# Transposes placed later behind a down projection, and split weight sums in the sample layers

### What does this kernel compute?

```python
def layer(x, ...):
    h = rmsnorm(x, g_pre_mix)
    z = h @ w_in                      # 1024 -> 4608
    ...
    x = x + rmsnorm(m @ w_out, g_post_mix)
    f = jnp.square(jax.nn.relu(rmsnorm(x, g_pre_ffn) @ w_up)) @ w_down   # 1024 -> 4096 -> 1024
    x = x + rmsnorm(f, g_post_ffn)
    return x, new_buf, v_rows
```

### Which lines change?

It has two parts. In the last steps of a feed-forward part that isn't the last layer's, the transposes of a finished tile ask for their place in TensorE's order 1.3 us, not 0.3 us, after the estimated end of the scaling; the first two tiles of the sample block keep 0.3 us. And in the sample block (`NP == 2`) the last weight sum, B21 + B22, which stood behind the first tile's additions to `nb` and `og0`, is split into its two slabs: the first is put behind both tiles' additions of that loop, the second behind the first tile's additions in the loop that follows. The mixer's transposes keep 0.3 us.

```diff
-        def norm_tail(i, k, hT):
+        def norm_tail(i, k, hT, margin=0.3):
...
-            yield S.ready(("hst", q)) + 0.3, True
+            yield S.ready(("hst", q)) + margin, True
...
-        def start_norm(i, k, hT):
+        def start_norm(i, k, hT, margin=0.3):
             yield S.ready(k[0] if isinstance(k, tuple) else ("x", k)), False
-            yield from norm_tail(i, k, hT)
+            yield from norm_tail(i, k, hT, margin)
...
-                def wsum(o, a_, b_, op):
-
-                    for q in range(2):
+                def wsum(o, a_, b_, op, qs=(0, 1)):
+
+                    for q in qs:
                         ko, wo = slab(bi, l, SL_DN + o + q)
...
-                def final_chain(i, halves, bi=bi, last=last, has_next=has_next, nbi=nbi, nV=nV):
+                def final_chain(i, halves, bi=bi, last=last, has_next=has_next, nbi=nbi, nV=nV, NP=NP):
...
                     if not last:
-                        yield from start_norm(i, xk, nV["hT"])
+                        yield from start_norm(i, xk, nV["hT"], 0.3 if NP == 2 and i < NP else 1.3)
...
                     held.add(b)
                     Wb[p] = b
-                    if p == 0:
+                    if p == 0 and NP == 3:
                         wsum(B21, B21, B22, add)
+                if NP == 2:
+                    wsum(B21, B21, B22, add, (0,))
                 release_w(B11)
...
                     S.op("dve", [("nb", p)], [("ps", b)],
                          lambda e, b=b, p=p: e.tensor_tensor(out=ps[b][:, :], in0=ps[b][:, :], in1=nb[p][:, :], op=add),
                          cost=dve_us(512))
+                    if p == 0 and NP == 2:
+                        wsum(B21, B21, B22, add, (1,))
                 release_w(B22)
```

### What does the profiler show before the change?

The page is one execution under the profiler, slowest core; times in us unless marked ns, Lnnn a source line. Parts: engine busy times, 40 slices in busy tenths (PEclk is TensorE's granted clock), DMA queues, the critical chain, the costliest instruction groups (busy, mean ns, idle before and its releaser), DMA issues.

```text
span 3630.5 us, 64080 instructions; the slowest of 8 cores (3614.9 to 3630.5 us)
## 1 busy us (share of the span) xinstructions
PE 3573.4 (98%) x21764; PEld 2052.0 (57%) x21764; DVE 2287.3 (63%) x3866; ACT 1209.4 (33%) x2624; POOL 603.2 (17%) x1232
## 2 busy tenths in 40 slices
PE   8999999999999999999999999999999999999998
PEld 4554555555455555545545555554665665665664
DVE  4648656664755666575576657557656756756756
ACT  3232332423333233333324333332332332332331
POOL 2112110210211021021112102112210211211110
PEclk9999999999999999999999999999999999999999
DMA  9676564667556495755756566584986877877863
GB/s 179 111 142 112 105 110 90 117 112 138 105 107 126 99 193 102 128 106 106 140 87 114 103 117 116 95 162 100 189 153 116 157 140 126 160 136 128 161 110 89
DMA packets 79694, 452.48 MB, mean 125 GB/s; under 512 B 9744, under 2 KB 13456, under 8 KB 33424
## 3 DMA queue, kind: packets, MB, share of 16 engines
q0 software_dynamic: 60224, 388.62, 61.3%
q1 hardware_dynamic: 19152, 59.76, 5.6%
HBM read 820.70 MB, written 13.10 MB: 230 GB/s over the span
## 4 chain that ended last, share of the span: by engine, by line
PE 88%; DVE 4%; issue 3%; POOL 2%; DMA 2%; ACT 0%; POOLq 0%; DVEq 0%; ACTq 0%; SPq 0%
PE ps L419 63%; PE ps L1098 16%; PE ps L991 7%; PE ps L484 1%; POOL stt L439 1%; DVE wslot L1085 1%; DMA R<-w_spT 1%; DMA wslot<-wslab 1%; DVE hst L474 1%; PE ps L870 1%; DVE x L1138 1%; DVE R L1075 1%; POOL stt L444 0%; POOL wslot L337 0%; DMA x<-xp 0%
## 5 line engine op out<-in xcount | busy, mean ns | idle before, releaser
L419 PE MATMUL ps<-hTb,wslot 128*128 128x384 bf16 (+1 forms) x11520 | 1847.0, 318 | 12.4 <-DMA wslot<-wslab 5.0
L419 PEld LDWEIGHTS ps<-hTb,wslot 128*128 128x128 bf16 x11520 | 1120.6, 98 | 660.1 <-issue 25.0
L428 ACT ACTIVATE R<-ps 128x384 bf16<-128x384 f32 (+5 forms) x1208 | 577.1, 483 | 891.4 <-PE ps L419 861.2
L1098 PE MATMUL ps<-wslot,R 128*128 128x512 bf16 x3072 | 673.8, 379 | 5.2 <-DVE ps L1245 4.8
L1013 DVE TENSOR_TENSOR R<-R 128x384 bf16<-128x384 bf16 (+1 forms) x768 | 263.0, 346 | 519.6 <-ACT R L428 517.3
L1098 PEld LDWEIGHTS ps<-wslot,R 128*128 128x128 bf16 x3072 | 298.6, 98 | 361.7 <-issue 9.4
L337 POOL DMA_DIRECT2D wslot<-wslab x360 | 201.3, 562 | 1357.9 <-PE ps L419 774.4
L419 PE MATMUL ps<-R,wslot 128*128 128x384 bf16 (+1 forms) x2304 | 407.3, 317 | 1.8 <-DVE R L890 1.5
L428 ACT ACTIVATE sg<-ps 128x384 bf16<-128x384 f32 (+1 forms) x384 | 180.3, 473 | 467.7 <-PE ps L419 254.6
L419 PEld LDWEIGHTS ps<-R,wslot 128*128 128x128 bf16 x2304 | 223.3, 98 | 127.9 <-issue 3.6
L1085 DVE TENSOR_TENSOR wslot<-wslot 128x4096 bf16<-128x4096 bf16 x120 | 268.7, 2283 | 0.0
(11 more groups left out here) (98 smaller groups left out, 2420.2 us busy)
## 6 DMA issues: line engine op xcount, KB each, us to landing
wslot<-wslab POOLq DMA_DIRECT2D x359, 1024.0 KB, 14.9
x<-xp SPq DMA_DIRECT2D x16, 512.0 KB, 25.3
yp<-x SPq DMA_DIRECT2D x16, 512.0 KB, 14.5
gpre<-g_pre_m SPq DMA_DIRECT2D x12, 512.0 KB, 13.4
gpre<-g_pre_f SPq DMA_DIRECT2D x12, 512.0 KB, 8.2
gpost<-g_pm SPq DMA_DIRECT2D x12, 512.0 KB, 11.0
gpost<-g_pf SPq DMA_DIRECT2D x12, 512.0 KB, 5.9
R<-b_sp SPq DMA_DIRECT2D x22, 256.0 KB, 9.3
```

The source lines that it names most:

```text
L419: r = e.matmul(ps[b][:, 0:N], lhsT=lh, rhs=rh, start=(at + q == 0), stop=(at + q == total - 1))
L428: lambda e: e.activation(out=out, in_=in_, func=func, **kw), cost=act_us(N), after=after)
L1098: r = e.matmul(ps[b][:, :], lhsT=lhs(8 * q + k, p), rhs=sv[:, k, :], start=(start and q == 0 and k == 0), stop=(q == 1 and k == 7), skip_g ...
```

### What were the times without the change?

| | before |
|---|---|
| time, median of 3 runs | 3660.75 us |
| the 3 runs | 3660.75, 3630.88, 4139.18 us |
| the profiled execution: its own time | 3631.54 us |
| its span (slowest core) | 3630.5 us |
| spans of the 8 cores | 3614.9 to 3630.5 us |
| TensorE busy with matmuls | 3573.4 us, 98% |
| VectorE busy | 2287.3 us, 63% |
| ScalarE busy | 1209.4 us, 33% |
| GpSimd busy | 603.2 us, 17% |
| granted clock of TensorE, all cores | 0.997 to 0.999 |
| chain that ended last, by engine | TensorE 88%, VectorE 4%, issue 3% |
| weight sums on VectorE (L1085) | 120, 2283 ns each |
| transposes on TensorE (L484) | 1088, 219 ns each |

### What happened to the run time?

New time over old: 0.9959, so close to no change.

The changed kernel took 0.9959 of the time of before, with a 95% interval of 0.9940 to 0.9979: 0.4% faster. The profiled execution took 3620.67 us after 3631.54 us, 10.9 us less (0.3%, inside the interval); the shortest run took 3619.93 us after 3630.74 us.

The account below looks back on a forecast made before the run. TensorE, busy 98% of the span, was taken as the bound, so only its waits could be won: 4 us (additions) plus 3 us (transposes), 7 us or 0.2%. Forecast 3626 us, range 3612 to 3663, against 3631.54 us profiled.

Parts of the forecast that it names:

- The predicted gain of 7 us: Whole kernel: 4 us from the first tile's additions plus 3 us from waits before transposes, 0.2%.
- 1.0 of 1.2 us in each of four sample layers: Sample layers: TensorE's wait for the first tile's additions, 1.2 us a layer, shrinks by 1.0 us, 4 us in all.
- The predicted order on VectorE: Sample layer: first tile's additions end near 3604.6, second's near 3608.9, when their product would start at about 3609.0.
- the step that failed: Transposes: later margin lets four more matmuls pass, about 0.9 us of work; six layers give 5 us, 3 counted.
- The discount: Waits before transposes: only 3 of 5 us counted, since some tiles' waits outlast the added work.
- The 5 us: Waits before transposes: 0.18 and 0.66 us covered in the layer shown, taken for six such layers.
- the row of waits that named the scaled rows: Before transposes: 13.0 us in 24 places; the rest was put in the mixer and sample tiles with the old margin.
- The feared cost: Next layer's first group: later transposes delay its copies by 2 us in each of nine layers, giving 3649 us.

### Why was the prediction right, and where its size fell short?

**The direction and the mechanism were right.** TensorE, 98% busy, sets the end, and the change alters none of its matmuls; only its waits could be won. In the mean of the 8 cores its listed waits fell from 42.1 to 30.1 us, 12.0 us, and the spans fell by 14.5 us; the profiled execution took 3620.67 us, where 3626 us had been predicted and 3631.54 us was the time before. The main cause of the 0.4% is those 12.0 us: TensorE no longer waits for VectorE at the end of a layer in most of the places where it did. (The predicted gain of 7 us, taken from 3631.54, gives 3624.5 us and not 3626.)

**The split was sized rightly.** The prediction counted 1.0 of 1.2 us in each of four sample layers, 4 us; the wait, 4.8 us in all, vanished from every core, and with the split alone the kernel took 0.9984 (0.9970 to 0.9999) of the time of before. The predicted order on VectorE came out to within 0.1 us: the second tile's additions end 0.1 us before TensorE wants them. That the amount of VectorE's work between the two tiles' additions counts was shown by moving the sums of both slabs there, 4.48 us: the second tile then waited 2.06 us a layer, and the kernel took 1.0044 (1.0022 to 1.0066) of the time of before.

**The later margin was sized too small, and this is the step that failed.** A transpose that asks for its place 1.3 us instead of 0.3 us after the scaling stands behind more matmuls, which cover its wait. The prediction put 5 us on this, and counted 3 of them because some tiles' waits would outlast it. With the margin alone the kernel took 0.9977 (0.9966 to 0.9988) of the time of before, 8.4 us less, and the waits before transposes fell by 7.0 us in the mean. Three things were wrong in the term.

- The discount was not needed: with the margin on the first three tiles alone 4.0 us of waits went, and none was left inside the down projection of the layer looked at.
- The 5 us were counted too high: on core 5 the third tile's wait (0.64 to 0.66 us) stood in all six layers, but the first tile's (0.18 us) in the first layer only, which makes 4.1 us.
- The larger error is that the second half of the gain was left out. It lies behind the layer's border, where the fourth to sixth tiles are transposed between the next layer's first matmuls; with the margin on those tiles alone 3.3 us went. Per layer that is a wait of 0.77 us and one of 0.26 us for one of 0.46 us, in six layers: 6 x (0.77 + 0.26 - 0.46) = 3.4 us.

**Why that half was overlooked.** The prediction took the row of waits that named the scaled rows, 13.0 us, and put all of it but 5 us down to the mixer and the sample tiles; the six waits of 0.26 us at the fifth tile, 1.6 us, are in it too. The row of 4.7 us in six places, which named an eviction by ScalarE, it did not use. That eviction (ScalarE emptying a bank of `ps`, which TensorE writes) was not what these transposes waited for. Five lines of the kernel before, at the first layer's border, from the timeline of all engines:

```profile
344.45 9.26 PE L419 MATMUL ps<-hTb,wslot 128*128 128x384 bf16 x56
...
346.42 0.49 ACT L428 ACTIVATE R<-ps 128x384 f32<-128x384 f32 x1 [0.96 <-DVE R L622]
...
352.95 1.28 DVE L474 SCALAR_TENSOR_TENSOR hst<-x,stt,gpre 128x1024 bf16<-128x1024 f32 x1
...
353.82 0.49 ACT L428 ACTIVATE R<-ps 128x384 bf16<-128x384 f32 x1
...
354.47 0.61 PE L484 MATMUL ps<-ident,hst 128*128 128x128 bf16 x8 [0.76 <-ACT R L428]
```

The program makes this transpose wait for two engines: for VectorE, which writes the scaled rows, and for ScalarE, which empties the bank that it writes. By the program's order that bank is, at each of the six borders, the one that the layer's first group had filled, and here its eviction ended at 346.91 us, over 7 us earlier. The scaled rows were done at 354.23 us, 0.24 us before the transposes began. The label went to another eviction that happened to end at 354.31 us. So all 17.7 us of waits before transposes were waits for VectorE's scaled rows, and the margin acts on both rows. This is read from the program and the trace; no run changed the bank alone. The Trainium skill, in "Perfetto Trace Analysis", section "Identifying Dependency Chains", says to read the semaphores waited on from the instruction itself, and that one with several engines to wait for may carry extra conditions ahead of it; the case bears out the first: the condition on ScalarE, read from the program, is one that had been met over 7 us before, while the list of waits named the eviction that ended last.

**The feared cost did not come.** The prediction's way to a slower kernel was that the later transposes delay the copies for the next layer's first group. TensorE's wait for that copy is 3.2 us in four places before and after, on every core.

**What is not accounted for.** The spans fell by 14.5 us in the mean, the listed waits by 12.0 us. Most of the rest goes with the clock: the granted clock of the 8 cores was 0.9978 in the mean before and 0.9982 after, which over 3620 us is some 1.5 us, an estimate. Of this 0.6 us lies at the last sample layer's opening, where three of the eight cores lost 1.67 us before and none after (3 x 1.67 / 8). That the change brought the higher clock isn't shown, since each kernel has one profile here. About 1 us stays open; waits for weights alone vary between 2.6 and 15 us from core to core after the change, so it is within what one profiled run can't resolve.

### What carries over to other kernels?

Where a busy engine's order is fixed in advance by an estimate, look at each place where it meets another engine's result, and put as much of its own ready work in front as the measured wait is long. The gain here was close to the sum of those waits less the new ones (12.0 us of waits, 14.5 us in the mean of the spans), and that sum can be counted from the trace before anything is built. Add up every row of waits of the instructions that move, whatever releaser it names, where an instruction waits for more than one engine. Work that is moved off one tile's path lands on the next one's: a sum split in halves fitted with 0.1 us to spare, and the whole sum in the same place cost 0.4%.

### What was not expected of the hardware?

Several short waits close together can cost more than their sum, though they don't each time. In the kernel before, the third sample layer on core 5 ended with waits of 1.20, 0.84 and 0.94 us within 18 us, and the next 80 matmuls took 10.56 us; the same 80 after the second sample layer, with the same three waits, took 8.89 us. Both stand in the timeline of TensorE, core 5, of the kernel before:

```profile
3086.10 8.89 PE L419 MATMUL ps<-hTb,wslot 128*128 128x256 bf16 x80 [0.94 <-DVE hTb L490]
...
3354.43 10.56 PE L419 MATMUL ps<-hTb,wslot 128*128 128x256 bf16 x80 [0.94 <-DVE hTb L490]
```

The stretches of the same core around the second of these, with columns for us, PE busy and count, granted clock, DMA share and GB/s, show what differed:

```profile
3338.00:3354.00 16.00, 14.65 (x79) 1.00 1.01 166
3354.00:3364.00 10.00, 9.57 (x73) 0.83 1.04 216
3364.00:3374.00 10.00, 10.00 (x79) 1.00 1.00 175
```

The granted clock was 0.83 over 10 us, so part of that stretch ran at the lower of the two levels, 1.2 GHz instead of 2.4; it was whole again in the next. Three of the eight cores had this after the third sample layer, and none after the change, which took one of the three waits away. But the other five cores had the same waits there at full clock, and so had all eight in the kernel with the later margin on the later tiles only, so what decides it stays open. The kernel with both slabs of the last sum behind the first tile's additions, with waits of 2.06 and 2.21 us, had 21 such stretches below full clock between 2700 and 3600 us, over all cores, where before had 4; at 1.67 us each that is some 3.5 us a core (17 x 1.67 / 8), an estimate from these rows, and a part of the 13 us that were not expected of it (16 us slower, where 3 had been forecast). Most of the others lie in its listed waits, which are 12.0 us longer than before, some 3 of them as expected. The Trainium skill, in "TensorE: Matmul & The Clock Gate", section "A second HAM failure mode: psum-queue depth-cycling", tells of a kernel whose frequent short idles between groups let the clock swing between its two levels while the single matmul keeps its time; the traces agree so far as idles of 0.8 to 2.2 us came before such stretches; no run here shows that they bring them each time.
